# Order of VectorE and ScalarE work at the first norm, the first MLP's exit and the last gate block of a hybrid decoder step

### Which function is being tuned?

```python
def rmsnorm(x, g):
    y = x * lax.rsqrt(jnp.mean(x * x, axis=-1, keepdims=True) + NORM_EPS) * g

def odd_mixer(x, ...):
    p = rmsnorm(x, g_norm) @ w_in
    gate = jax.nn.gelu(p[..., :LRU_WIDTH])
    xc, conv_new = causal_conv(p[..., LRU_WIDTH:], s_conv, conv_w, conv_b)
    h, lru_new = rg_lru(xc, s_lru, w_r, b_r, w_i, b_i, lam)
    return (gate * h) @ w_out, lru_new, conv_new

def rg_lru(x, h0, ...):                     # in 8 blocks of 128 columns
    r = sigmoid(x @ w_r + b_r); i = sigmoid(x @ w_i + b_i)
    log_a = -LRU_C * r * softplus(-lam); a = exp(log_a)
    b = sqrt(-expm1(2 * log_a)) * (i * x)   # h[t] = a[t] h[t-1] + b[t]

def channel_mixer(x, g_norm, w_up, w_down):
    return square(relu(rmsnorm(x, g_norm) @ w_up)) @ w_down
```

### What was edited?

First norm: the seven additions of squares (`first_sum`) come in a row, and the low part of weight 4 after them. Exit of the first MLP (`residual`, r = 2): the last four squares go into rows that are free there (`HV0`, three of `HB`), ScalarE no longer waits before them, and VectorE makes all sums after the last low part of x. Last gate block: ScalarE reads r7 and i7 ahead of the seventh gelu (`gelu_gate(KT - 2)`), which moves behind the square root; VectorE runs the last recurrence ahead of the seventh product (`use_gate(KT - 2)`), and the last gate's scaling comes after two more low parts.

```diff
--- before.py
+++ after.py
@@ -424,6 +424,11 @@
         def sq_used(r, i):
             return 5 if i == KT - 1 and r % 2 else 0
 
+        def sq_at(r, i):
+            if r == 2 and i >= 4:
+                return (HV0[:, :], HB[:, 0, :], HB[:, 1, :], HB[:, 4, :])[i - 4]
+            return TT[:, sq_row(r, i), :]
+
         def pieces(x):
             return x.rearrange("p a b -> p (a b)")
 
@@ -1381,9 +1386,9 @@
                 last.then_inc(w_hi, 1)
 
             def square(r, i, k):
-                if i >= 4:
+                if i >= 4 and r != 2:
                     act.wait_ge(ssq_add, SSQ_N * (r - 1) + max(i - 3, sq_used(r, i)))
-                act.activation(TT[:, sq_row(r, i), :], X[:, k, :], ACT.Square).then_inc(sq_done, 1)
+                act.activation(sq_at(r, i), X[:, k, :], ACT.Square).then_inc(sq_done, 1)
 
             def unit_hi(layer, at, source):
 
@@ -2100,13 +2105,12 @@
                 act.wait_ge(x_free, 3 + k + 1)
                 mix_hi(k)
 
-            gelu_gate(KT - 2)
-            hi(STREAM[f"gate{KT - 2}"] + SLOTS)
             n = KT - 1
             act.wait_ge(conv_done, KT)
             read_plain(f"r{n}", XP[:, 0:T], ACT.Sigmoid, bias=p_col("b_r", n))
             act.wait_ge(states_done, n)
             inputs_of(n)
+            hi(STREAM[f"gate{KT - 2}"] + SLOTS)
             read_wait(act, f"r{n}")
             act.activation(TT[:, 3, :], XP[:, 0:T], ACT.Tanh, scale=sp4[:, n:n + 1]).then_inc(gates_done, 1)
             free_hi(0)
@@ -2114,6 +2118,7 @@
             free_hi(1)
             act.wait_ge(gates_done, 3 * n + 1)
             act.activation(TT[:, 3, :], TT[:, 3, :], ACT.Sqrt).then_inc(gates_done, 1)
+            gelu_gate(KT - 2)
             for k in range(2, KT - 1):
                 free_hi(k)
             gelu_gate(n)
@@ -2478,11 +2483,9 @@
 
             dve.memset(M[:, :, :, :], 0.0).then_inc(m_zero, 1)
             dve.memset(UR[:, :, :], 0.0)
-            for k in range(1, 6):
+            for k in range(1, KT):
                 first_sum(k)
             lo_w(4)
-            first_sum(6)
-            first_sum(7)
             lo_w(5)
             build_xa(0)
             build_angles(0)
@@ -2700,7 +2703,7 @@
                 dve.wait_ge(sq_done, sq_base(r) + k + 1)
                 if k > 1:
                     dve.wait_ge(ssq_add, SSQ_N * (r - 1) + k - 1)
-                tt(TT[:, 3, :], TT[:, 3, :], TT[:, sq_row(r, k), :], ALU.add).then_inc(ssq_add, 1)
+                tt(TT[:, 3, :], TT[:, 3, :], sq_at(r, k), ALU.add).then_inc(ssq_add, 1)
 
             def unit_lo(layer, at, count, source):
 
@@ -2854,15 +2857,13 @@
                     tt(cut(X[:, m, :]), cut(X[:, m, :]), down_bank(m), ALU.add).then_inc(evict[0], 1)
                     if m:
                         x_lo(m - 1)
-                    if m >= 3:
-                        sum_square(r, m - 2)
                     if m == 3:
                         lo_w(POOL_LOADS)
-                    if m == 5:
+                x_lo(KT - 1)
+                for k in range(1, KT):
+                    sum_square(r, k)
+                    if k == 1:
                         lo_w(POOL_LOADS + 1)
-                x_lo(KT - 1)
-                sum_square(r, KT - 2)
-                sum_square(r, KT - 1)
                 lo_w(POOL_LOADS + 2)
                 lo_w(POOL_LOADS + 3)
 
@@ -3185,15 +3186,15 @@
                     conv(n + 2)
                     lo_w(STREAM[f"xb{n + 2}"] + SLOTS)
             take_gate(KT - 2)
-            use_gate(KT - 2)
             lo_w(STREAM[f"gate{KT - 2}"] + SLOTS)
             mix_lo(0)
             mix_lo(1)
+            recur(KT - 1)
+            use_gate(KT - 2)
+            mix_lo(2)
+            mix_lo(3)
             dve.wait_ge(hb_ready, KT - 1)
             take_gate(KT - 1)
-            mix_lo(2)
-            mix_lo(3)
-            recur(KT - 1)
             mix_lo(4)
             use_gate(KT - 1)
             mix_lo(5)
```

### What did one profiled run look like?

One profiled execution on the slowest core, in us unless ns is written; L12 is line 12 of the kernel. 1 busy time (PEld: TensorE's weight loads), 2 busy tenths in 40 slices (PEclk: granted clock), 3 DMA queues, 4 the chain that ended last, 5 costly groups with the idle time before them and its releaser, 6 DMA issues.

```text
span 2152.2 us, 39963 instructions
## 1 busy us (share of the span) xinstructions
PE 2101.2 (98%) x15422; PEld 2032.0 (94%) x15422; DVE 1653.9 (77%) x2424; ACT 888.3 (41%) x1302; POOL 178.3 (8%) x151
## 2 busy tenths in 40 slices
PE   8999999999999999999999999999999999999998
PEld 8998788999999999999998999999999999999997
DVE  8887776798778788797768776658787887977866
ACT  5323451454334343334345455525343443343342
POOL 0000000002012021021000000000120210210201
PEclk9999999999999999999999999999999999999999
DMA  4333224601111111111111111111111111111112
GB/s 177 124 94 119 86 97 137 219 21 43 57 49 42 65 39 39 60 56 39 59 47 62 45 44 42 39 47 40 57 42 58 39 44 65 47 39 58 58 40 81
DMA packets 59139, 140.80 MB, mean 65 GB/s; under 512 B 6416, under 2 KB 30640, under 8 KB 59056
## 3 DMA queue, kind: packets, MB, share of 16 engines
q1 hardware_dynamic: 52720, 121.84, 16.9%
q0 software_dynamic: 3888, 14.16, 1.9%
q10 hardware_dynamic: 2448, 3.64, 0.5%
HBM read 120.62 MB, written 18.99 MB: 65 GB/s over the span
## 4 chain that ended last, share of the span: by engine, by line
PE 79%; DVE 12%; issue 5%; ACT 2%; DMA 1%; SPq 1%; DVEq 0%; POOL 0%; ACTq 0%; POOLq 0%
PE acc L752 25%; PE acc L1216 17%; PE acc L1161 17%; PE ms L1161 8%; PE ms L1216 6%; PE ms L752 3%; DVE TT L2137 2%; DVE X L2137 1%; DVE HB L2140 1%; DVE sum L2137 1%; ACT WH L1393 1%; PE acc L1001 1%; DVE XL L2140 1%; DVE WL L2137 1%; DVE HL L2137 1%
## 5 line engine op out<-in xcount | busy, mean ns | idle before, releaser
L752 PE MATMUL acc<-XH,WH 128*128 128x352 f32 x1072 | 354.3, 330 | 10.4 <-ACT XP L1666 2.5
L752 PE MATMUL acc<-XL,WH 128*128 128x352 f32 x1072 | 344.6, 322 | 0.0
L1216 PE MATMUL acc<-HH,WH 128*128 128x264 f32 x1176 | 335.9, 286 | 8.3 <-DVE HB L2140 8.3
L752 PE MATMUL acc<-XH,WL 128*128 128x352 f32 x1048 | 337.8, 322 | 0.0
L1216 PE MATMUL acc<-HL,WH 128*128 128x264 f32 x1176 | 335.0, 285 | 0.0
L1216 PE MATMUL acc<-HH,WL 128*128 128x264 f32 x1176 | 334.6, 285 | 0.0
L2137 DVE TENSOR_TENSOR X<-X,acc 128x528 f32<-128x528 f32 (+2 forms) x358 | 265.4, 751 | 61.8 <-PE acc L752 55.8
L1216 PEld LDWEIGHTS acc<-HH,WH 128*128 128x128 f32 x1176 | 221.1, 188 | 11.3 <-DVE HB L2140 11.3
L2137 DVE TENSOR_TENSOR WL<-WR,WH 128x512 fp32r<-128x512 f32 (+1 forms) x195 | 160.0, 821 | 85.8 <-ACT WH L1393 60.8
L752 PEld LDWEIGHTS acc<-XH,WH 128*128 128x128 f32 x1072 | 201.7, 188 | 22.7 <-issue 14.7
L1216 PEld LDWEIGHTS acc<-HH,WL 128*128 128x128 f32 x1176 | 221.4, 188 | 0.0
(11 more groups left out here) (464 smaller groups left out, 5218.2 us busy)
## 6 DMA issues: line engine op xcount, KB each, us to landing
WR<-in_w_mlp SPq DMA_DIRECT2D x64, 512.0 KB, 3.2
WD<-in_w_mlp SPq DMA_DIRECT2D x64, 512.0 KB, 3.2
WR<-in_w_stream POOLq DMA_DIRECT2D x27, 512.0 KB, 4.3
WR<-in_w_stream SPq DMA_DIRECT2D x24, 512.0 KB, 3.2
X<-in_x_t SPq DMA_DIRECT2D x8, 528.0 KB, 9.7
LA<-in_x_t SPq DMA_DIRECT2D x24, 176.0 KB, 2.5
xz_scratch<-LA SPq DMA_DIRECT2D x24, 176.0 KB, 1.8
X<-xz_scratch SPq DMA_DIRECT2D x8, 528.0 KB, 6.6
```

The lines of the kernel that those rows point to most:

```text
L752: return pe.matmul(out, lhs, rhs, start=start, stop=stop)
L1216: last = pe.matmul(B_PAIR[q][:, h, :], ring(w, at)[:, q * P:(q + 1) * P], x[:, h, :], start=p in (D_S1, D_A11, D_A12) and k == 0 and j == ...
```

### How long did it take before?

| | |
|---|---|
| median of 3 runs | 2164.32 us (2156.48 to 2166.91) |
| profiled execution | 2153.98 us, span 2152.2 us |
| TensorE busy, share of the span | 2101.2 us, 98% |
| VectorE | 1653.9 us, 77% |
| ScalarE | 888.3 us, 41% |
| GpSimd | 178.3 us, 8% |
| chain that ended last | PE 79%, DVE 12%, issue 5%, ACT 2% |

### What was expected?

The prediction took TensorE as the bound, so its stalls at three places set the change's worth: gate block +6.8, first norm -1.1, MLP exit -0.6, about +5 us. It forecast 2168 us, 8 times in 10 within 2158 to 2177.

### What happened to the run time?

The edit hardly moved the run time (+0.43%).

The changed kernel took 2170.89 us (median of 22 runs, 2162.95 to 2179.45), the kernel before 2161.4 us (22 runs, 2154.23 to 2169.37). The ratio is 1.0043, 95% interval 1.003 to 1.0056: slower by 6.5 to 12.1 us. This lies within 0.5% and above no change.

A forecast was written before the change was run, and what follows sets the result against it.

The forecast's parts named there:

- taking the last gate late would stall the second projection for about 9 us, and start it 5.1 us later: Last gate block: the second output projection waits for the late take of the last gate; TensorE idle about 9 us, start 5.1 us later.
- the clock dip behind the new wait would cost 1.7 us, net +6.8 us for the block: Last gate block: idle TensorE ahead of the second output projection costs a clock dip like the old one, 1.7 us; net +6.8 us.
- the first norm would give up to 1.1 us, if VectorE doesn't take it back: First norm: the weight remainder of 1.13 us leaves the chain ahead of the norm, saving 1.1 us at most.
- the MLP exit would give 0.6 us: First MLP's exit: stalls before the projection go, VectorE's work up to the last sum stays, the norm's matmul waits; -0.6 us.
- The sum: Whole kernel: 6.8 - 1.1 - 0.6 = about +5 us, giving 2168 us.
- TensorE is what ends last in 98% of the span: Whole kernel: TensorE ends last almost everywhere, 98% of the span, so the change is worth its stalls at three places.
- The other side: Gate block: gate taken early enough that TensorE never waits; 2.5 + 1.7 + 1.1 + 0.6 us saved, 2158 us; no separate chance.

### Why was the prediction right in its main step, and two of its terms were not?

The main cause of the slowdown is the new VectorE order in the last gate block. The scaling that reads the last gate out of its accumulator was put behind the last recurrence (7.1 us) and two more low parts (2.3 us), and the second output projection, which needs that accumulator, waited 9.16 us for it. With the gate block's two orders changed alone the kernel took 2170.39 us against 2162.22 (ratio 1.0037); with them put back and the rest of the change kept, 2163.85 us (ratio 1.0005); with the new ScalarE order but the scaling ahead of the recurrence and of those low parts, 2163.66 us (ratio 1.0002), and the wait was 2.26 us.

- **That taking the last gate late would stall the second projection for about 9 us, and start it 5.1 us later** was right: 9.16 us and 4.9 us. It could be read off the old trace by laying the durations of the rows end to end in the new order.
  - Each engine works through its own list in order. The changed kernel's trace shows it: TensorE stood still from 1366.8 (1375.91 less 9.16), and VectorE came to the scaling at 1374.61, after a recurrence that TensorE did not need yet. The Trainium skill, "PSUM — Partial Sum Buffer", section "Engine vs sequencer instructions", calls VectorE's and ScalarE's queues strict first in, first out, and says that matmuls start in program order; the trace agrees, since the first projection's second block, whose low part was made by 1362.9, stood behind the second projection's first block all that time.
- **That the clock dip behind the new wait would cost 1.7 us, net +6.8 us for the block** was close: 1.25 us behind the wait, 6.2 us in all, and 5.6 us with this block changed alone. The net counts on the dip that the kernel before had behind its 2.46 us wait. With the old order and the other two parts changed the same wait had no dip, and the block was 1.5 us shorter; against that profile the new order costs 7.7 us, and 7.2 with this block changed alone.
- **That the first norm would give up to 1.1 us, if VectorE doesn't take it back:** VectorE took it back. The norm came 0.95 us earlier in its stretch, and TensorE's next wait, for ScalarE's read of WIN, grew from 0.6 to 1.8 us. VectorE had the same list of work up to that point, only in another order. What the forecast left out is the clock: it fell to 0.50 behind the longer wait, and 1.7 us were lost, in the changed kernel's profile and in that of the kernel with the gate block put back. As one profile with the old order of the first norm (that of the kernel with the scaling ahead of the recurrence) lost 5.0 us there, by a fall of its own, the price of the order stays open.
- **That the MLP exit would give 0.6 us** was wrong in sign, and no row gave the 0.6. The step that failed counted the start of the norm's matmuls and not what a new wait does to the clock. The start did not move (25.85 us after the fourth residual addition, before 25.90), because VectorE's work up to the last sum is the same. But three short waits, 2.2 us in sum, of which the longest was 1.5, became one of 2.83 us, and behind it the granted clock was 0.50: the six norm matmuls took 3.70 us in place of 2.21. So the term is +1.5 us, not -0.6.
- **The sum** was forecast as about +5 us. The runs give 9.5 us (6.5 to 12.1), the traces 6.2 + 1.5 = 7.7 us without the fall behind the first norm and 9.4 with it. Between the forecast and 7.7 us lie the exit's 2.1 us and the first norm's 1.1 us, less 0.6 us at the gate block. That the time, 2170.89 us, came within 3 us of the forecast 2168 is in part luck: the forecast stood on a kernel before of about 2163 us, and 22 runs of it gave 2161.4.
- **That TensorE is what ends last in 98% of the span** misread the page: 98% is its busy share, and 79% its share of the chain that ended last. No term of the sum hangs on it.
- **The other side, that the gate is taken early enough for TensorE not to wait,** did not come. Even with the scaling ahead of the recurrence a wait of 2.26 us was left, since the seventh gelu, which the scaling must follow, sits behind the square root and a table load. That order was level with the kernel before (ratio 1.0002), not faster.

Open: whether the exit or the first norm alone is slower. Their 1.5 and 1.7 us are read from traces, the first from all five profiled kernels, where the new exit had the fall in both of its profiles and the old one in none of three; in the runs, first norm and exit together lie between -2.8 and +4.8 us. How the 9.16 us divide between the recurrence and the two low parts ahead of the scaling was not measured by a run of its own.

### What carries over to other kernels?

Before an operation is moved ahead in an engine's list, look at what it moves back: here the read that frees an accumulator was worth more than the recurrence that it had to make way for, though that recurrence ends a long chain. In a stage where an engine is busy throughout, reordering its list can move a wait and not remove it, as it did at the first norm and at the exit. And several short waits of TensorE can be cheaper than one long one: at the exit three of 2.2 us in sum had no fall of the clock behind them, and one of 2.83 us had.

### What did the runs show of the hardware?

- A wait of nearly the same length at the same place had two outcomes. Ahead of the last gate's product TensorE waited 2.46 us in the trace before, and the clock was at 0.50 in a window of 2 us behind it; with only the first norm and the exit changed it waited 2.47 us, and the clock stayed at 1.00. Ahead of the first norm in its old order, TensorE waited 2.78 and 2.89 us in two profiles with the clock at 1.00 behind it; in a third, with the same instructions up to there, it waited 2.84 us, and the clock was at 0.50 from 50 to 62 us. The Trainium skill, "TensorE: Matmul & The Clock Gate", section "Part 1: The HAM clock gate (the "warmup" mystery)", says that the clock has two levels, 1.2 and 2.4 GHz, and that the number of matmuls at the lower one differs between runs of the same kernel; these traces agree.
- Two profiled executions of the same first 1100 us of instructions differed by 12.8 us, and the slower one had the granted clock at 0.89 to 0.97 in four windows of 60 us where the other had 1.00. A single pair of profiles, 13.9 us apart here, said about one and a half times what the change costs (9.5 us); the pieces had to be measured between two marks inside each stage.
